# Long convolution: transforms on folded halves with a half-sample shift

## The diff under test

The 256 rows are kept as first half p = 0..127 and reversed second half (255 - p). Their sum and difference are formed first, and the transforms are taken around the middle between samples, so that each frequency tile of the input needs one matmul per cosine or sine instead of two. The taps are folded likewise for three of their five spectra. The inverse gives two parts, whose sum and difference are the two halves. A record count: forward 4 x 4 for 4 x 8, taps 28 for 40, inverse 2 x 8 for 2 x 16.

```diff
-MORE_LAST_STEP = (16, 17, 18, 18, 21)
+MORE_LAST_STEP = (17, 16, 18, 18, 21)
...
-               PLACE["mix", 18]: [(slot, "kernels_mixed") for slot in AHEAD_OF[0:2]],
-               PLACE["mix", 21]: [(slot, "spec_summed") for slot in AHEAD_OF[2:6]],
+               PLACE["mix", 18]: [(AHEAD_OF[0], "kernels_mixed")],
+               PLACE["mix", 21]: [(slot, "spec_summed") for slot in AHEAD_OF[1:6]],
...  # TensorE
-        def forward(z, f):
-            for b, mat in ((2 * f, fwd_cos), (2 * f + 1, fwd_sin)):
-                for t in range(TT):
-                    step = mm(banks[(6, 7, 3, 4)[b]][:, :], mat[:, t, chunk(f)], z[:, t, :], start=t == 0, stop=t == TT - 1)
-            step.then_inc(forward_done, 1)
+        def forward(f):
+            mm(banks[(6, 3)[f]][:, :], z_cos[:, f, :], zx[:, 0, f, :], start=True, stop=True)
+            mm(banks[(7, 4)[f]][:, :], z_sin[:, f, :], zx[:, 0, 1 - f, :], start=True, stop=True).then_inc(forward_done, 1)
...  # spectrum(o, n)
+            if n < 2:
+                for t in range(TT):
+                    step = mm(bank, (kernel_even, kernel_last)[n][:, t, :], ks[:, o, t, :], start=t == 0, stop=t == TT - 1)
+            else:
+                nc.tensor.wait_ge(folded, taps_folded(o, (2, 5, 3)[n - 2]))
+                matrix, src = ((kernel_even_sin, kf[:, o, 0, :]), (kernel_odd, folded_taps[o][1]),
+                               (kernel_odd_sin, folded_taps[o][0]))[n - 2]
+                step = mm(bank, matrix, src, start=True, stop=True)
...
-        def inverse(t):
-            for n, (mat, y) in enumerate(((inv_cos, yr), (inv_sin, yi))):
-                for f in range(TT):
-                    step = mm(banks[6 + t][:, :], mat[:, f, chunk(t)], y[:, f, :], start=n + f == 0, stop=n + f == TT)
-            step.then_inc(back_done, 1)
+        def inverse():
+            for b, (first_part, second_part) in enumerate((((inv_cos, yr, 0), (inv_sin, yi, 1)), ((inv_sin, yi, 0), (inv_cos, yr, 1)))):
+                for n, (mat, y, f) in enumerate((first_part, second_part)):
+                    step = mm(banks[6 + b][:, :], mat[:, f, :], y[:, f, :], start=n == 0, stop=n == 1)
+                step.then_inc(back_done, 1)
...  # s = 26 and 27
-                inverse(0)
+                inverse()
                 head_products(2)
             if s == 27:
                 head_products(3)
-                inverse(1)
...  # ScalarE
+            if s == 26:
+                nc.scalar.wait_ge(back_done, 2 * TT)
+                nc.scalar.copy(q_part, banks[7][:, :]).then_inc(z_copied, 1)
             if s == 27:
                 head_exps(3)
...
         round_tile(mix_at(N_MIX + 1))
+        reverse_gate2(0, 3)
         load_table(ACT.Sqrt)
+        reverse_gate2(3, 1)
         square_head(3)
...
-        for t in range(TT):
-            nc.scalar.wait_ge(gate2_turned, t + 1)
-            nc.scalar.copy(gate2[:, t, :], banks[t][:, :]).then_inc(gate2_copied, 1)
...  # VectorE
-        def multiply_z1(t):
-            nc.vector.wait_ge(back_done, t + 1)
-            tt(zx[:, 0, t, :], banks[6 + t][:, :], zx[:, 1, t, :], ALU.mult).then_inc(z1_ready, 1)
+        def multiply_z1(n):
+            nc.vector.wait_ge(folded, x1_folded)
+            nc.vector.wait_ge(back_done, 1)
+            tt(zx[:, 0, n, :], banks[6][:, :], zx[:, 1, n, :], ALU.mult)
+            nc.vector.wait_ge(back_done, 2)
+            tt(prod[:, n, :], banks[7][:, :], zx[:, 1, 1 - n, :], ALU.mult).then_inc(z1_products, 1)
...
         conv_sides(19)
+        nc.vector.wait_ge(z_copied, 5)
+        for t, op in enumerate((ALU.add, ALU.subtract)):
+            tt(zx[:, 1, t, :], banks[6][:, :], q_part, op).then_inc(vector_chain, 1)
+            y_parts = chain()
...  # GpSimd
+        for o in range(2):
+            nc.gpsimd.wait_ge(conv_left, 4 * o + 4)
+            nc.gpsimd.tensor_copy(gate2[:, o, :].rearrange("p (c n) -> p c n", c=HC), cv[:, 4 * o:4 * o + 4, T - 1:P - 1:-1]).then_inc(folded, 1)
...
+        for o in range(2):
+            nc.gpsimd.wait_ge(z_copied, 2 * o + 2)
+            first_half, second_half = z_halves[2 * o:2 * o + 2]
+            tt(zx[:, o, 0, :], first_half, second_half, ALU.add)
+            tt(zx[:, o, 1, :], first_half, second_half, ALU.subtract).then_inc(folded, 1)
+
+        for o in range(2):
+            plus, minus = folded_taps[o]
+            nc.gpsimd.wait_ge(folded, taps_folded(o, 0))
+            nc.gpsimd.wait_ge(kernels_mixed, 2 * o + 2)
+            tt(plus, kf[:, o, 0, :], kf[:, o, 1, :], ALU.add).then_inc(folded, 1)
+            nc.gpsimd.wait_ge(folded, taps_folded(o, 1))
+            tt(kf[:, o, 0, :], kf[:, o, 0, :], kf[:, o, 1, :], ALU.subtract).then_inc(folded, 1)
+            nc.gpsimd.tensor_copy(plus[0:1, :], kf[0:1, o, 1, :]).then_inc(folded, 1)
+            tt(minus, ks[:, o, 0, :], ks[:, o, 1, :], ALU.subtract).then_inc(folded, 1)
+            nc.gpsimd.wait_ge(folded, taps_folded(o, 4))
+            nc.gpsimd.tensor_copy(minus[0:1, :], ks[0:1, o, 0, :]).then_inc(folded, 1)
         for i in range(2 * TT):
             f = i % TT
             if i == 2:
+                for n in range(2):
+                    nc.gpsimd.wait_ge(z1_products, n + 1)
+                    tt(zx[:, 0, n, :], zx[:, 0, n, :], prod[:, n, :], ALU.add).then_inc(folded, 1)
                 rest_tile(BY_GPSIMD[0])
```

More of the change, by code:

```diff
@@ L208 @@
 for _name, _n in (("emb", T), ("tri_mask", 2 * P), ("head_rows", M_HEADS * P), ("window", TT * HALF),
-                  ("fwd_cos", TT * T), ("fwd_sin", TT * T), ("fwd_cos_a", TT * P), ("fwd_sin_a", TT * P),
-                  ("inv_cos", TT * T), ("inv_sin", TT * T), ("pick", TT * KEPT)):
+                  ("z_cos", TT * P), ("z_sin", TT * P), ("kernel_even", TT * P), ("kernel_last", TT * P),
+                  ("kernel_odd", P), ("kernel_even_sin", P), ("kernel_odd_sin", P),
+                  ("inv_cos", TT * P), ("inv_sin", TT * P), ("pick", TT * KEPT), ("pick_folded", TT * KEPT)):
     CONST1[_name] = _at
@@ L256, in build @@
         c1 = sb("const1", [N_CONST1], one)
+        sb("const1_end", [192], one)
         cv = sb("cv", [20, T], one)
@@ L361, in build @@
     window = c1t("window", HALF)
-    fwd_cos, fwd_sin, inv_cos, inv_sin = (c1t(n, T) for n in ("fwd_cos", "fwd_sin", "inv_cos", "inv_sin"))
-    fwd_cos_a, fwd_sin_a = c1t("fwd_cos_a", P), c1t("fwd_sin_a", P)
+    z_cos, z_sin, inv_cos, inv_sin = (c1t(n, P) for n in ("z_cos", "z_sin", "inv_cos", "inv_sin"))
+    kernel_even, kernel_last = c1t("kernel_even", P), c1t("kernel_last", P)
+    kernel_odd, kernel_even_sin, kernel_odd_sin = (c1v(n, P) for n in ("kernel_odd", "kernel_even_sin", "kernel_odd_sin"))
     tri_mask = c1v("tri_mask", 2 * P).rearrange("p (d n) -> p d n", d=2)
@@ L370, in build @@
     x_in = mixT
-    pick = c1t("pick", KEPT)
+    pick, pick_folded = c1t("pick", KEPT), c1t("pick_folded", KEPT)
+    z_halves = [spec_r[0][:, 0, :], spec_r[0][:, 1, :], hm[:, 0, :], hm[:, 1, :]]
+    folded_taps = [[hm[:, 0, :], hm[:, 1, :]], [kb[:, 1, 0, :], kb[:, 1, 1, :]]]
+    q_part, gate2_back = spec_i[0][:, 0, :], spec_i[1][:, 0, :]
     q_rows = up_rows
@@ L485, in spread_bank, with taps_folded @@
         return 0 if i % 2 else 2
+    z_folded, x1_folded = 3, 4
+    def taps_folded(o, n):
+        return 4 + 5 * o + n
     def sync_program():
@@ L626, in turn_z @@
             for t in range(TT):
+                if t:
+                    nc.tensor.wait_ge(folded, n + 1)
                 if n:
@@ L759, in tensor_program @@
                 nc.tensor.wait_ge(taps_loaded, 48)
-                nc.tensor.wait_ge(z_copied, 4)
-                forward(zx[:, 0, :, :], 0)
+                nc.tensor.wait_ge(folded, z_folded)
+                forward(0)
             if s == 17:
@@ L774, in tensor_program @@
                 nc.tensor.wait_ge(og_sigmoid, TT)
-                forward(zx[:, 0, :, :], 1)
+                forward(1)
             if s == 20:
@@ L794, in tensor_program @@
             if s == 23:
-                nc.tensor.wait_ge(z1_ready, TT)
-                forward(zx[:, 0, :, :], 0)
+                nc.tensor.wait_ge(folded, taps_folded(1, 5) + 2)
+                forward(0)
                 head_products(1)
@@ L818, in tensor_program, with turn_mixed @@
         for t in range(TT):
+            if t:
+                nc.tensor.wait_ge(z_copied, 7)
             for c in range(HC):
-                step = nc.tensor.transpose(banks[t][:, chunk(c)], cv[:, 16 + c, chunk(t)], ident)
+                src = gate2_back[:, chunk(c)] if t else cv[:, 16 + c, chunk(0)]
+                step = nc.tensor.transpose(banks[t][:, chunk(c)], src, ident)
             step.then_inc(gate2_turned, 1)
-        def turn_mixed(src, room):
+        def turn_mixed(src, picked, room):
             for c in range(HC):
                 for t in range(TT):
-                    step = mm(banks[room[c]][:, KEPT_COLS], src[:, t, chunk(c)], pick[:, t, :], start=t == 0, stop=t == TT - 1)
```

(48 more changed lines are left out.)

30 lines of the change are left out of this document (14 added, 16 removed).

## The program it belongs to

```python
def two_sided_fft_conv(u, k_fwd, k_bwd, bias):      # u (1, 256, 512); k_fwd, k_bwd (256, 512)
    kern = jnp.concatenate([k_fwd, jnp.zeros_like(k_fwd[:1]), k_bwd[:0:-1]], axis=0)
    K = jnp.fft.rfft(kern, axis=0)
    U = jnp.fft.rfft(u, n=2 * S, axis=1)
    return jnp.fft.irfft(U * K[None], n=2 * S, axis=1)[:, :S] + u * bias

hn = rms_norm(x, norm_mix_pre)                       # x (1, 256, 1024)
cv = short_conv3(hn @ w_in, conv_w, conv_b)          # 3 taps along the tokens
y_m = group_rms(mlstm(...) * o_gate, ...)            # 4 heads, from cv and values
z = cv[hv]
z = cv[x1] * two_sided_fft_conv(z, filt[:, 0, 0], filt[:, 1, 0], fb[0])
z = cv[x2] * two_sided_fft_conv(z, filt[:, 0, 1], filt[:, 1, 1], fb[1])
y_h = group_rms(z, 8, hyena_norm_w)
x = x + rms_norm(concat([y_m, y_h]) @ w_out, ...)
# then an MLP (1024 -> 4096 -> 1024), and a second block with attention, pooling and 128 x 128 experts
```

## Baseline

| | |
|---|---|
| time, median of 3 runs | 582.36 us (581.58 to 582.61) |
| profiled execution | 585.7 us; slowest core's span 584.4 us (576.8 to 584.4 on the 8 cores) |
| busy over the span | TensorE 90%, VectorE 68%, ScalarE 49%, GpSimd 18% |
| 80 to 100 us | TensorE 20.0 us busy, VectorE 17.3 us, ScalarE 7.0 us, GpSimd 0.0 us |
| 100 to 140 us | TensorE 38.8 us, VectorE 24.0 us, ScalarE 19.5 us, GpSimd 5.5 us |
| 140 to 180 us | TensorE 37.8 us, VectorE 37.2 us, ScalarE 22.4 us, GpSimd 10.3 us |

### Profiler output for the unedited kernel

The page is one execution under the profiler, slowest core; times in us unless marked ns, Lnnn a source line. Parts: engine busy times, 40 slices in busy tenths (PEclk is TensorE's granted clock), DMA queues, the critical chain, the costliest instruction groups (busy, mean ns, idle before and its releaser), DMA issues.

```text
span 584.4 us, 9049 instructions; the slowest of 8 cores (576.8 to 584.4 us)
## 1 busy us (share of the span) xinstructions
PE 523.9 (90%) x3401; PEld 396.9 (68%) x3401; DVE 395.6 (68%) x743; ACT 287.6 (49%) x672; POOL 102.3 (18%) x115
## 2 busy tenths in 40 slices
PE   4999999999997999999999999999999777776764
PEld 4776667566766988999999899988678652221221
DVE  3888887577896657997897887878251586434333
ACT  4748343382464548999996454445452122111112
POOL 1000000210320211443340010012200052233300
PEclk9999999999998999999999999999999966555555
DMA  8969755367220597999999899993883569999993
GB/s 234 276 219 299 227 169 171 119 191 230 85 73 0 150 320 232 306 308 306 273 298 317 282 319 301 302 322 128 228 288 92 200 192 324 330 336 335 336 331 125
DMA packets 33627, 139.87 MB, mean 239 GB/s; under 512 B 3877, under 2 KB 4144, under 8 KB 29296
## 3 DMA queue, kind: packets, MB, share of 16 engines
q1 hardware_dynamic: 27648, 100.68, 54.9%
q0 software_dynamic: 5648, 38.26, 20.2%
q10 hardware_dynamic: 288, 0.36, 0.3%
HBM read 139.15 MB, written 0.13 MB: 238 GB/s over the span
## 4 chain that ended last, share of the span: by engine, by line
PE 64%; DMA 16%; DVE 13%; ACT 4%; issue 3%; SPq 0%; ACTq 0%; DVEq 0%
PE psum L555 17%; DMA experts<-in_experts,expert_i 14%; PE psum L554 8%; PE psum L511 6%; PE psum L513 6%; PE psum L512 6%; PE psum L656 3%; DMA ring<-in_tiles 2%; PE psum L636 2%; DVE w_lo L1541 2%; PE psum L826 1%; PE psum L1125 1%; PE psum L621 1%; PE psum L1017 1%; PE psum L1008 1%
## 5 line engine op out<-in xcount | busy, mean ns | idle before, releaser
L555 PE MATMUL psum<-ff,w_hi 128*128 128x448 f32 x256 | 81.0, 374 | 0.2 <-DVE w_lo L1541 0.2
L555 PE MATMUL psum<-h,w_hi 128*128 128x448 f32 x256 | 79.9, 375 | 0.0
L511 PE MATMUL psum<-h,w_hi 128*128 128x256 f32 (+1 forms) x256 | 77.0, 301 | 1.1 <-DVE w_lo L1541 0.8
L1541 DVE TENSOR_TENSOR w_lo<-ring,w_hi 128x512 fp32r<-128x512 f32 x98 | 65.9, 713 | 16.9 <-ACT w_hi L1156 16.5
L2048 DVE CUSTOM_DVE_ANT_0 experts<-experts,psum 128x1024 f32<-128x1024 f32 x32 | 39.0, 1221 | 54.8 <-DMA experts<-in_experts,expert_i 52.0
L512 PE MATMUL psum<-h,w_hi 128*128 128x256 f32 (+1 forms) x256 | 72.0, 281 | 0.0
L513 PE MATMUL psum<-h,w_lo 128*128 128x256 f32 (+1 forms) x256 | 71.9, 281 | 0.0
L554 PE MATMUL psum<-ff,w_lo 128*128 128x224 f32 x248 | 66.6, 268 | 0.2 <-DVE w_lo L1541 0.2
L1156 ACT CAST w_hi<-ring 128x512 fp32r<-128x512 f32 x100 | 57.7, 618 | 14.6 <-PE psum L513 8.6
L554 PE MATMUL psum<-h,w_lo 128*128 128x224 f32 x224 | 60.2, 269 | 0.1
L1541 DVE TENSOR_TENSOR w_lo<-ahead,w_hi 128x512 fp32r<-128x512 f32 x72 | 48.1, 705 | 16.1 <-ACT w_hi L1156 14.7
(11 more groups left out here) (368 smaller groups left out, 996.5 us busy)
## 6 DMA issues: line engine op xcount, KB each, us to landing
ring<-in_tiles SPq DMA_DIRECT2D x71, 512.0 KB, 7.1
ahead<-in_tiles SPq DMA_DIRECT2D x68, 512.0 KB, 7.3
more_ring<-in_tiles SPq DMA_DIRECT2D x49, 512.0 KB, 7.0
const<-in_const POOLq DMA_DIRECT2D x1, 1504.0 KB, 9.4
mixT<-in_x SPq DMA_DIRECT2D x2, 512.0 KB, 8.8
const<-in_const POOLq DMA_DIRECT2D x2, 512.0 KB, 7.9
xT<-in_x_kept SPq DMA_DIRECT2D x1, 896.0 KB, 8.2
ks<-in_filt_w POOLq DMA_DIRECT2D x1, 512.0 KB, 7.0
```

The costliest lines, as they stand in the source:

```text
L511: mm(out, weight[0], moving[0], start=start, stop=False, skip_group_check=skip)
L555: step = mm(banks[bank][:, 0:2 * KEPT], w[0], both, start=begin, stop=last and c == DC - 1)
L1541: tt(w_lo[:, turn(j) % 2, half(n)], tile_of(j)[:, half(n)], w_hi[:, turn(j) % 2, half(n)], ALU.subtract).then_inc(rest_by_vector, 1)
```

## On the chip

Slower: a run takes 3.5% more time than it did.

The changed kernel took 602.33 us (median of 5 executions, 601.49 to 603.79) against 582.36 us: a ratio of 1.0349 with a 95% interval of [1.0333, 1.0365], 20 us slower where 4.4 us of gain were forecast. The profiled execution took 602.1 us, its slowest core's span is 600.8 us.

A forecast was written before the change was run, and what follows sets the result against it. TensorE was taken to set the pace up to the first inverse, VectorE from there to the mixing stage's end. Savings of 11.1 and 1.6 us less givebacks gave 3.1 us, taken as 4.5 for overlap: 578 us, between 572 and 584.

The forecast's parts named there:

- the folding of inputs and taps: GpSimd's new folding passes, where VectorE is already 87% busy, were to cost 2 us.
- dropped records: Up to the end of the first inverse, 26 records fewer on TensorE at 0.43 us each: 11.1 us saved.
- a wait taken away: Records dropped after the first inverse were to remove only VectorE's 1.57 us wait for a tile.
- givebacks: Costs set against the saving: 1.2, 1.3, 2.0, 1.5, 2.3 and 1.3 us.
- case for the other side: All thirteen folding passes cost VectorE 0.94 us each, 12 us instead of 2; TensorE waits; about 586 us; slower 0.16.
- three products: After the first inverse VectorE does three products where one stood: 1.2 us given back.
- two GpSimd sums: The two sums before the second forward transform were to cost 1.3 us.
- a late modulation tile: One modulation tile is fetched only when its slot's previous tile has been used: 1.5 us given back.
- ScalarE's wait: ScalarE waits for the whole second inverse before rounding the next tile and the last head's exponentials: 2.3 us given back.
- the longer end: At the stage's end two half sums and a reversed copy stand ahead of the head norms: 1.3 us given back.

## Afterwards

### Why the prediction was wrong

**The main cause: the folding of inputs and taps was taken at 2 us and cost about 9.** The prediction set 11.1 us of dropped records and 1.6 us of a wait taken away against 9.6 us of givebacks; of these, 2 us were for GpSimd's folding passes (ten of full width and four copies of one row). A kernel without any folding reaches the output stage 9.3 us sooner than the changed one, and on the cores with the higher clock it takes as long as the old kernel (583.7 against 584.3 us). The changed kernel, on a chip where no core fell to the lower clock, took 593.8 us against 584.7: the 9 us that are the change's own. The other 11 of the 20 us in the measured comparison came with a granted clock of 0.81 on some cores; what sets that off stays open, as told below.

**How it failed.** The price of a pass was read from a VectorE operation that had met one pass and took 1.41 us instead of 0.47. The prediction's case for the other side put the full 0.94 us on thirteen passes and came to 12 us. That is not far from the 9 that were lost, and TensorE did wait for VectorE as it says; but the loss did not come as 0.94 us a pass, and its 586 us should have been 588 to 589 by its own sum (10 us more givebacks). What none of it held is that passes that follow each other without a gap hold one short VectorE operation until the last is through: the negation of the gate peaks, 0.41 us alone, took 5.51 us beside four passes of 1.27 to 1.32 us. The same negation took 5.52 us in the old kernel once four such passes were added to it, and that kernel became 7.8 us slower (609.78 against 601.99 us on its chip); with the four passes moved to VectorE it was back at 0.41 us. Whether a gap between the passes would let it through, no run shows. TensorE needed its result and stood still for 3.9 us. It then ran at 0.50 of its clock, the lower of its two levels (1.2 GHz), until about 93 us; a run whose idle matmuls kept TensorE busy in the wait stayed at 1.00 (2.4 GHz) there and reached tile s = 17 1.5 us sooner. The folding of the taps then stretched two remainders from 1.29 to 4.02 us together. Against the kernel without folding the loss is 5.1 us at tile s = 15, 7.7 us at s = 17 and 9.4 us at s = 20.

**And moving the work did not cure it.** With all folding on VectorE these operations aren't stretched, but VectorE is busy for 9.7 to 9.8 of every 10 us from 80 to 110 us, and only 3 to 4 us of the 9 come back (589.55 and 590.5 us in the two of four executions with no core at the lower clock, against 593.8). That VectorE was already 87% busy there was said in the prediction; that this leaves little room for the folding on either engine wasn't drawn from it.

**The dropped records: right.** Dropping 26 records from TensorE's path was to save 0.43 us each. Eight records of the inverse take 3.45 us, so 0.43 us each. Without the folding, tile s = 23 is reached 7.4 us sooner than in the old kernel; the forecast for that stretch, 11.1 less 1.2 for three products, 1.3 for two GpSimd sums and 1.5 for a late modulation tile, was 7.1 us. The three terms taken off were not measured one by one.

**VectorE's wait of 1.57 us for a tile at s = 24, which was to go away: missed.** It became 3.75 us, and 3.81 us without folding. TensorE, with fewer products to do, waits 2.96 us for a head's weights from VectorE there, and then runs at a granted clock of 0.50, its lower level (1.2 GHz), from 148 to 154 us, against 1.00 (2.4 GHz) before. On TensorE's timeline of the changed kernel, core 2, the weighted values take 0.64 us after that wait; in the kernel before they took 0.39 us:

```profile
148.64 0.80 PE L697 MATMUL psum<-v_sb,wts 128*128 128x129 f32 x2 [2.96 <-DVE wts L1701]
...
150.10 0.64 PE L700 MATMUL psum<-v_sb,wts 128*128 128x129 f32 x2
```

```profile
146.72 0.39 PE L682 MATMUL psum<-v_sb,wts 128*128 128x129 f32 x2
```

So 2.3 us are lost from s = 23 to s = 24 where 1.6 us were to be won: the time taken from TensorE became a wait, and the wait was followed by 6 us at half the clock.

**ScalarE's wait and the longer end: right.** ScalarE's wait for the whole second inverse cost 2.4 us (2.3 forecast): with ScalarE's copy moved behind the exponentials of the last head, the way from s = 26 to s = 27 was 7.79 us as in the old kernel, against 10.18 us. The end of the stage from s = 27 on took 1.0 us longer than in the old kernel, measured without folding (1.3 forecast).

Together, at the output stage: 7.4 - 2.3 - 2.4 - 1.0 = 1.7 us ahead without the folding, 7.65 us behind with it. The prediction's sum of 3.1 us was raised to 4.5 because givebacks might overlap; no run shows such an overlap.

**The lower granted clock of some cores: not in the sum.** In the measured comparison the slowest cores lost another 11 us or so: in each execution two to six cores had a mean clock of about 0.85 and took 596 to 602.5 us, the rest 583 to 591 us. On core 6 the clock fell from 1.00 to 0.81 between 94 and 96 us, while TensorE was busy without a gap, and was back at 1.00 from 258 us on; in between it was at 0.81 apart from shorter stretches at or near 0.50 (start and end, length, then busy us and instructions of TensorE, weight loads, VectorE, ScalarE and GpSimd, then the granted clock, the DMA share and GB/s):

```profile
92.00:94.00 2.00, 2.00 (x14) 1.59 (x13) 2.00 (x3) 1.13 (x3) 1.04 (x1) 1.00 0.75 211
...
96.00:98.00 2.00, 2.00 (x5) 0.89 (x4) 2.00 (x3) 0.08 (x1) 2.00 (x3) 0.81 0.63 193
...
254.00:256.00 2.00, 2.00 (x13) 1.94 (x12) 1.88 (x3) 1.70 (x6) 1.46 (x1) 0.81 0.74 274
...
270.00:300.00 30.00, 30.00 (x196) 27.95 (x195) 24.67 (x40) 27.54 (x71) 11.46 (x12) 1.00 0.91 293
```

What sets this off stays open. Idle time of TensorE at 80 us is not needed for it: with idle matmuls in the wait TensorE was busy without a gap from 76 us on and kept 1.00 until 94 us, and was at 0.81 from 96 to 104 us all the same; that kernel was 4.4 us slower than the old one on its chip (ratio 1.0074 [1.0050, 1.0097]). Nor is it enough: core 2 of the changed kernel had the same wait, and not the 0.81 behind it. The change isn't needed either: on another chip one of four executions of the changed kernel showed the lower clock and two of seven of the old one; on two more chips the old kernel ran at a lowered clock throughout, on four of the cores (0.81 to 0.82) or on all (0.86 to 0.88). So the 11 us can't be laid to the change with certainty.

The figure agrees with what the Trainium skill's "TensorE: Matmul & The Clock Gate", Part 1, says of a peak-current limiter: it holds TensorE at 13/16 of 2.4 GHz, 81%. That section lets it take a whole die for as long as the load lasts. The runs show otherwise here: in one profiled execution of the kernel with all folding on VectorE, cores 2 and 3 were at 0.81 while cores 0 and 1 of their die were at 1.00, and on core 6 of the changed kernel the clock was back at 1.00 while TensorE went on without a gap (270 to 300 us: 30.00 us busy).

**The blocking itself.** VectorE's negation ran from 80.13 to 85.64 us, the four passes of GpSimd from 80.39 to 85.36 us. The Trainium skill's "SBUF — State Buffer", section "Who interferes with whom", describes a port pair that VectorE and GpSimd share and that one instruction locks for its whole length, with `tensor_scalar` among the operations that can take it. The trace agrees that the one is held up for the whole length of the other's pass; that the cause is this port pair is not shown by a run. The trace differs in how often: by the section the engine that issues first goes first and one instruction holds the pair, and here the negation, whose start is recorded 0.26 us before the first pass, ended behind the fourth.

### What to carry to other kernels

Before moving work to an idle GpSimd, look at which VectorE operations will run beside it, and price the longest unbroken run of its passes, not one pass: a short VectorE operation on the path may be held up by all of them (5.5 us beside four passes of 1.3 us here). Count a saving on one engine only as far as the next step that waits for another; here 7.4 us were saved by tile s = 23 and 1.7 us of them reached the output stage even with the folding left out. Give the kernel before its own runs on the same chip: the same kernel took 582 and 585 us on two chips and 602 and 623 us on two others.

### What the runs showed of the hardware that was not expected

- A VectorE negation of 4x512 elements takes 0.41 us alone and 5.51 to 5.53 us beside four GpSimd passes in a row, in the changed kernel on all eight cores, and 5.52 us in the old kernel with four passes added.
- Beside GpSimd passes, VectorE operations with two inputs get longer and so do the passes: two remainders together went from 1.29 to 4.02 us, a GpSimd pass from 1.27 to 2.20 us; with the taps folded on VectorE the remainders were back at 1.29 us.
- After waits of TensorE of 3 to 4 us the granted clock was 0.50 for some 6 us (86 to 92 and 148 to 154 us on core 2 of the changed kernel); small matmuls that took 0.39 us took 0.64 us.
- The granted clock of 0.81 came over pairs of cores, not over whole dies alone (in one execution with all folding on VectorE cores 2 and 3 were at 0.81 for most of 90 to 246 us, cores 0 and 1 at 1.00), and differed from chip to chip for the same kernel: cores 4 to 7 at 0.81 to 0.82 in every execution on one, all cores at 0.86 to 0.88 on another.
